# Fewer matmuls on ones at the start, and finer input parts for the first products

## The diff under test

The number of matmuls on ones goes from seven to three. Input part 1 is loaded, split and multiplied in two halves of the tokens, as part 0 was in its load and its high split before; for both parts DVE now makes the low split by halves as well, and PE does all three products of the first half before those of the second. (Before, PE took only the high-by-high products of part 0 by halves.) Parts 2 and 3, loaded as one transfer of 1 MB before, are two transfers of 512 KB, and the fourth forget piece is issued behind part 3, as before. All sums are the same.

```diff
@@ -116,14 +116,14 @@
 V_ALL = 48
 C_IDENT, C_NEGM, C_MASK = 0, 128, 256
 C_ALL = C_MASK + LEVELS * P
-X_PARTS = [(0, 1), (1, 2), (2, 4), (4, 6), (6, 8)]
-X_PART_OF = (0, 1, 2, 2, 3, 3, 4, 4)
+X_PARTS = [(0, 1), (1, 2), (2, 3), (3, 4), (4, 6), (6, 8)]
+X_PART_OF = (0, 1, 2, 3, 4, 4, 5, 5)
 
 SEMS = """
-vec_in ident_in negm_in mask_in xa_in x0_in x1_in x2_in x3_in x4_in f0_in f1_in f2_in f3_in f4_in f5_in
+vec_in ident_in negm_in mask_in xa0_in xa1_in x0_in x1_in x2_in x3_in x4_in x5_in f0_in f1_in f2_in f3_in f4_in f5_in
 raw0_in raw1_in raw2_in raw3_in raw4_in raw5_in raw6_in raw7_in raw8_in raw9_in raw10_in xown_in gfin_in
 f_hi f_lo w_hi w_lo linear_done half_done quarter_done dve_chain act_chain ones_made qz_made rounded
-lb_diff lb_exp x_first x_hi x_lo x_sq_made x_sq norm0_pe r_ready rtok_ready
+lb_diff lb_exp x_first_hi x_first_lo x_hi x_lo x_sq_made x_sq norm0_pe r_ready rtok_ready
 f_left f_sig f_clamped lf_ready f_scan ep_exp kd_ready kdT_pe kdT_done i_left S_pe S_left
 q_left gate_left sig_q sig_g qbT_pe qb_ready qaT_pe qT_ready
 v_left d_ready e_ready qk_ready s_done pred_done qe_ready o_done ms_ready rs_ready ya_ready yaT_pe ya_hi ya_lo
@@ -239,7 +239,7 @@
             return ps[:, b:b + 2, :].rearrange("p a b -> p (a b)")
 
         raw_in = [sem[f"raw{i}_in"] for i in range(11)]
-        x_in = [sem[f"x{i}_in"] for i in range(5)]
+        x_in = [sem[f"x{i}_in"] for i in range(6)]
         f_in = [sem[f"f{i}_in"] for i in range(6)]
 
         def raw_arrived(e, u):
@@ -288,11 +288,12 @@
                 sp_.dma_start(F_raw[:, c0:c1], forget_w[P * c0:P * c1].rearrange("(p c) -> p c", p=P)).then_inc(f_in[i], 16)
 
             for i, (k0, k1) in enumerate(X_PARTS):
-                load_forget(i)
-                if i == 0:
-
-                    sp_.dma_start(x_raw[:, 0, 0:HALF], xT[0, :, 0:HALF]).then_inc(sem["xa_in"], 16)
-                    sp_.dma_start(x_raw[:, 0, HALF:], xT[0, :, HALF:]).then_inc(x_in[0], 16)
+                if i != 3:
+                    load_forget(i - (i > 3))
+                if i < 2:
+
+                    sp_.dma_start(x_raw[:, i, 0:HALF], xT[i, :, 0:HALF]).then_inc(sem[f"xa{i}_in"], 16)
+                    sp_.dma_start(x_raw[:, i, HALF:], xT[i, :, HALF:]).then_inc(x_in[i], 16)
                     continue
                 sp_.dma_start(x_raw[:, k0:k1], xT[k0:k1].rearrange("k p t -> p k t")).then_inc(x_in[i], 16)
             load_forget(5)
@@ -388,24 +389,24 @@
 
 
             pe.wait_ge(sem["ones_made"], 1)
-            for _ in range(7):
+            for _ in range(3):
                 pe.matmul(ps[:, 7, :], ones[:], ones[:, 0:1].broadcast_to([P, HALF]), start=True, stop=True)
 
 
             for k in range(KT - 1):
                 pe.wait_ge(sem["f_hi"], F_PIECE_OF[k] + 1)
-                if k == 0:
-                    pe.wait_ge(sem["x_first"], 1)
-                    for h in range(3):
-                        forget(h, 0, 0, slice(0, 1))
-                pe.wait_ge(sem["x_hi"], k + 1)
-                for n in range(3):
-                    if n == 1:
-                        pe.wait_ge(sem["f_lo"], F_PIECE_OF[k] + 1)
-                    elif n == 2:
-                        pe.wait_ge(sem["x_lo"], k + 1)
-                    for h in range(3):
-                        forget(h, k, n, slice(1, 2) if (k, n) == (0, 0) else slice(0, 2))
+
+                for half in range(2 if k < 2 else 1):
+                    first = k < 2 and half == 0
+                    for n in range(3):
+                        if n == 0:
+                            pe.wait_ge(sem["x_first_hi" if first else "x_hi"], k + 1)
+                        elif n == 1:
+                            pe.wait_ge(sem["f_lo"], F_PIECE_OF[k] + 1)
+                        else:
+                            pe.wait_ge(sem["x_first_lo" if first else "x_lo"], k + 1)
+                        for h in range(3):
+                            forget(h, k, n, slice(half, half + 1) if k < 2 else slice(0, 2))
                 if k == 6:
                     pe.wait_ge(sem["x_sq"], KT - 1)
                     pe.wait_ge(sem["ones_made"], 1)
@@ -897,9 +898,12 @@
                 lo_of(F_lo[:, c0:c1], F_raw[:, c0:c1], F_hi[:, c0:c1]).then_inc(sem["f_lo"], 1)
 
             def input_lo(k):
-                dve.wait_ge(sem["x_hi"], k + 1)
-                dve.scalar_tensor_tensor(X_lo[:, k], x_raw[:, k], vec[:, V_MIX + k:V_MIX + k + 1], X_hi[:, k].bitcast(F32),
-                                         ALU.mult, ALU.subtract).then_inc(sem["x_lo"], 1)
+                for half, cols in enumerate((slice(0, HALF), slice(HALF, T)) if k < 2 else (slice(0, T),)):
+                    first = k < 2 and half == 0
+                    dve.wait_ge(sem["x_first_hi" if first else "x_hi"], k + 1)
+                    dve.scalar_tensor_tensor(X_lo[:, k, cols], x_raw[:, k, cols], vec[:, V_MIX + k:V_MIX + k + 1],
+                                             X_hi[:, k, cols].bitcast(F32), ALU.mult, ALU.subtract)\
+                       .then_inc(sem["x_first_lo" if first else "x_lo"], 1)
 
             def add_square(n):
 
@@ -910,7 +914,6 @@
 
             forget_lo(0)
             dve.wait_ge(sem["vec_in"], 16)
-            dve.wait_ge(sem["x_first"], 1)
             input_lo(0)
             forget_lo(1)
             input_lo(1)
@@ -1411,12 +1414,15 @@
             act.dma_start(vec[:], vecs).then_inc(sem["vec_in"], 16)
             forget_hi(0)
             act.wait_ge(sem["vec_in"], 16)
-            act.wait_ge(sem["xa_in"], 16)
-            f(X_hi[:, 0, 0:HALF], x_raw[:, 0, 0:HALF], scale=vec[:, V_MIX:V_MIX + 1]).then_inc(sem["x_first"], 1)
-            act.wait_ge(x_in[0], 16)
-            f(X_hi[:, 0, HALF:], x_raw[:, 0, HALF:], scale=vec[:, V_MIX:V_MIX + 1]).then_inc(sem["x_hi"], 1)
+            def input_halves_hi(k):
+                act.wait_ge(sem[f"xa{k}_in"], 16)
+                f(X_hi[:, k, 0:HALF], x_raw[:, k, 0:HALF], scale=vec[:, V_MIX + k:V_MIX + k + 1]).then_inc(sem["x_first_hi"], 1)
+                act.wait_ge(x_in[k], 16)
+                f(X_hi[:, k, HALF:], x_raw[:, k, HALF:], scale=vec[:, V_MIX + k:V_MIX + k + 1]).then_inc(sem["x_hi"], 1)
+
+            input_halves_hi(0)
             forget_hi(1)
-            input_hi(1)
+            input_halves_hi(1)
             square(0)
             forget_hi(2)
             input_hi(2)
```

## The computation

```python
def rms_norm(x, gain):
    xf = x.astype(jnp.float32)
    y = xf * lax.rsqrt(jnp.mean(xf * xf, axis=-1, keepdims=True) + EPS)
    return (y * gain.astype(jnp.float32)).astype(x.dtype)

def hgrn2_mixer(q, f_pre, i, g, lb, norm_gain):
    ...
    f = lbf + (1.0 - lbf) * jax.nn.sigmoid(f_pre.astype(f32))
    k = 1.0 - f
    log_f = jnp.log(f)
    ...

def reference(x, mem, g_mix, w_in, ...):
    ...
        h = rms_norm(x, g_mix[l])
        q_a, f_a, i_a, o_a, q_b, k_b, v_b = jnp.split(h @ w_in[l], IN_OFFSETS, axis=-1)
        y_a = hgrn2_mixer(q_a, f_a, i_a, o_a, lb_all[l], g_hgrn[l])
        y_b = stick_breaking_mixer(q_b, k_b, v_b)
    ...
```

## Where the time went without the edit

| | before |
|---|---|
| time, median of 3 runs | 480.25 us (480.23 to 480.29) |
| the profiled execution's own time | 480.37 us |
| span of its slowest core (core 4) | 478.6 us; the other cores 475.0 to 478.3 us |
| granted PE clock, mean by core | 0.993 to 0.999 |
| PE busy | 465.9 us (97%) |
| DVE busy | 331.2 us (69%) |
| ACT busy | 289.8 us (61%) |
| chain of waits, by engine | PE 80%, DMA 8%, DVE 5%, ACT 4%, issue 2% |

### Its profile

How to read it: one execution, slowest core, us unless ns; L and a number is a source line. 1 busy time by engine, 2 the same in 40 slices (tenths; PEclk the granted TensorE clock), 3 DMA queues, 4 the chain that set the end, 5 groups by cost and what they waited for, 6 DMA issues and landing times.

```text
span 478.6 us, 6010 instructions; the slowest of 8 cores (475.0 to 478.6 us)
## 1 busy us (share of the span) xinstructions
PE 465.9 (97%) x2368; PEld 385.9 (81%) x2368; DVE 331.2 (69%) x327; ACT 289.8 (61%) x316; POOL 0.2 (0%) x4
## 2 busy tenths in 40 slices
PE   9999999999999999999999999899999999999995
PEld 4887888888887888888889898688788778888884
DVE  3795975640597777763723777897874799898973
ACT  5875745151645647553543967487566797777744
POOL 0000000000000000000000000000000000000000
PEclk9999999999999999999999999989999999999999
DMA  7945050232042051340228599999999769999901
GB/s 220 332 118 171 2 155 22 88 105 71 22 155 88 1 177 47 130 156 21 88 90 255 181 294 343 339 338 347 338 343 299 264 190 325 340 341 340 365 32 45
DMA packets 14524, 90.66 MB, mean 189 GB/s; under 512 B 1696, under 2 KB 2208, under 8 KB 4512
## 3 DMA queue, kind: packets, MB, share of 16 engines
q1 hardware_dynamic: 13488, 88.35, 55.4%
q10 hardware_dynamic: 1008, 1.93, 1.5%
HBM read 89.74 MB, written 0.52 MB: 189 GB/s over the span
## 4 chain that ended last, share of the span: by engine, by line
PE 80%; DMA 8%; DVE 5%; ACT 4%; issue 2%; SPq 0%; DVEq 0%; ACTq 0%
PE ps L361 43%; PE ps L385 9%; PE ps L348 9%; DMA raw<-weights 8%; PE ps L841 6%; ACT W_hi L1371 2%; DVE W_lo L885 2%; PE ps L392 2%; PE ps L541 2%; PE ps L654 1%; PE ps L590 1%; PE ps L516 1%; DVE sn L1040 1%; PE ps L530 1%; PE ps L766 1%
## 5 line engine op out<-in xcount | busy, mean ns | idle before, releaser
L885 DVE TENSOR_TENSOR W_lo<-raw,W_hi 128x2048 fp32r<-128x2048 f32 x77 | 174.7, 2287 | 59.6 <-ACT W_hi L1371 59.4
L1371 ACT ACTIVATE W_hi<-raw 128x2048 fp32r<-128x2048 f32 x77 | 146.7, 1914 | 45.1 <-PE ps L361 28.1
L361 PE MATMUL ps<-W_hi,X_hi 128*128 128x512 f32 x184 | 73.6, 400 | 0.0
L361 PE MATMUL ps<-W_hi,X_lo 128*128 128x512 f32 x184 | 71.9, 391 | 0.0
L361 PE MATMUL ps<-W_lo,X_hi 128*128 128x512 f32 x184 | 71.6, 389 | 0.0
L361 PEld LDWEIGHTS ps<-W_hi,X_lo 128*128 128x128 f32 x184 | 34.5, 188 | 7.5
L361 PEld LDWEIGHTS ps<-W_hi,X_hi 128*128 128x128 f32 x184 | 34.6, 188 | 6.7 <-issue 0.2
L361 PEld LDWEIGHTS ps<-W_lo,X_hi 128*128 128x128 f32 x184 | 34.6, 188 | 6.6
L361 PE MATMUL ps<-W_hi,x2T_hi 128*128 128x512 f32 x88 | 35.3, 401 | 0.0
L361 PE MATMUL ps<-W_hi,x2T_lo 128*128 128x512 f32 x88 | 34.5, 392 | 0.0
L361 PE MATMUL ps<-W_lo,x2T_hi 128*128 128x512 f32 x88 | 34.3, 390 | 0.0
(11 more groups left out here) (243 smaller groups left out, 847.8 us busy)
## 6 DMA issues: line engine op xcount, KB each, us to landing
raw<-weights SPq DMA_DIRECT2D x78, 1024.0 KB, 15.2
x_raw<-x_t SPq DMA_DIRECT2D x3, 1024.0 KB, 12.9
F_raw<-forget SPq DMA_DIRECT2D x1, 576.0 KB, 14.7
x_raw<-x_t SPq DMA_DIRECT2D x2, 256.0 KB, 5.5
x_raw<-x_t SPq DMA_DIRECT2D x1, 512.0 KB, 7.0
X<-x_own ACTq DMA_DIRECT2D x1, 512.0 KB, 12.5
gfin<-g_final_rows ACTq DMA_DIRECT2D x1, 512.0 KB, 11.0
F_raw<-forget SPq DMA_DIRECT2D x1, 448.0 KB, 17.3
```

Source lines behind the costliest of these rows:

```text
L361: mm = pe.matmul(bank, a(kx + k), w, start=(first and k == 0 and n == 0), stop=(last and k == 3 and n == 2), skip_group_check=True)
L885: dve.tensor_tensor(W_lo[s][:], raw[RAW_SLOT[u]][:], W_hi[s][:].bitcast(F32), ALU.subtract).then_inc(sem["w_lo"], 1)
L1371: return act.activation(dst, src, func, **kw)
```

## A guess before measuring

Until about 50 us PE's own stream was taken to bound core 4, the slowest. 480.25 us minus 2.0 for the earlier start plus 0.3 for supply and cores gave 478.6 us, range 477.5 to 481.0 us.

## Timing with the edit

New time over old: 0.9959, so close to no change.

| | before | after |
|---|---|---|
| time, median | 480.25 us | 478.81 us |
| ratio to before | | 0.9959 (95% interval 0.9944 to 0.9973) |
| the profiled execution's own time | 480.37 us | 479.38 us |
| span of its slowest core | 478.6 us (core 4) | 477.6 us (core 0), 477.1 us (core 4) |
| mean span of its eight cores | 476.95 us | 474.3 us |

The kernel became faster by 1.4 us in the medians, by 2.0 us (0.41%) in the ratio. The eight cores moved by very different amounts. This is the list of cores of the changed kernel: span, and mean granted PE clock.

What follows compares the result with a forecast made beforehand.

Steps and rivals of the forecast that it cites:

- PE starts near 7.5 instead of 9.48, minus 2.0 us: Start of PE's forget matmuls on core 4: with three matmuls on ones, real work starts 2.0 us earlier.
- It has to stay fed; no new gap over 0.3 us: PE on input parts 0 to 2: each part is ready before PE needs it, no new gap over 0.3 us.
- The strongest way to the other side is the clock; 3.3 us, 482 us: Rival at PE's start: idling behind ones slows part 0's 18 matmuls, 3.3 us more, 482 us; slower by over 0.2%: 0.14.
- What follows is started by PE's progress, so the gain should reach the end; 0.3 us off for supply and cores: Behind the forget matmuls: later stages, weight stream too, follow PE, so gain reaches end; 0.3 us off for supply, cores.

## Afterwards

### Why the prediction was right

**Main cause.** The kernel is faster (0.9959 of the time before, interval 0.9944 to 0.9973) because PE no longer multiplies ones while real work lies ready. On the slowest core of before the ones end at 6.1 us instead of running up to the forget products, the first forget product starts at 7.66 instead of 9.48 us, and the first value product at 54.89 instead of 57.07 us. That the number of matmuls on ones carries this was shown by putting seven back with all else changed: 1.0006 of the time before, so no gain. With five the ratio was 0.9968. But fewer ones were not enough: with three and the old input parts the kernel took 0.9989 of the time before (interval 0.9973 to 1.0004), which can't be told from no gain. The gain needs both the earlier start and the finer parts.

**"PE starts near 7.5 instead of 9.48, minus 2.0 us": right.** The slowest core of before (core 4) started at 7.66 us and was 2.18 us earlier at its first value product.

**"It has to stay fed; no new gap over 0.3 us": right for the changed kernel, in part by luck.** In its profile no core has such a gap once its forget products run. But the prediction said that part 2 (the third of the eight input parts) would be ready in time even inside the transfer of 1 MB, and so gave the finer parts no weight. On a core that starts at 5.5 to 6 us this is wrong. With three on ones, parts 0 and 1 by halves and the transfer of 1 MB kept, three cores that started at 5.6 to 6.4 us had gaps of 0.84, 0.92 and 2.15 us in front of part 2; for the last of them ACT began it only at 15.79 us. The same reasoning would have given 478.6 us for three on ones with none of the finer parts, and that kernel took 0.9989 of the time before, some 479.7 us, with no gain shown. That the change held both parts is the luck in the number.

**"The strongest way to the other side is the clock; 3.3 us, 482 us": right in kind, wrong in size and in reach.** It does happen: in the changed kernel's profiled execution one core of eight idled 2.49 us behind the ones and then ran at half clock. It cost 1.71 us and not 3.3, because the clock came back while part 0 was still being multiplied, and the prediction had charged all 18 matmuls of it; and it hit one core and not the one that the prediction followed. The other cores idled 0 to 1.56 us and kept the clock. But a fall on one core is enough: that core was the slowest of the eight (477.6 us), though only 0.5 us behind the next. With the old parts and three on ones the two slowest cores of the profiled execution had idled 2.06 and 2.42 us and fallen to 0.50, and the slowest core's mean clock was 0.991 in the median of the executions, against 0.995 for the kernel before. That fits a fall on that core in most of them, but the mean also counts falls near 308 us, so it is not shown.

**"What follows is started by PE's progress, so the gain should reach the end; 0.3 us off for supply and cores": right in size, by luck.** The 0.3 us was not worked out from any row. The fall of the clock on one core (1.71 us) and the pace of the later stages (421.5 against 420.6 us on the slowest cores) are both larger. From the first value product to the products of the HGRN2 state (L654 before, L655 after), 199.3 us later, nothing is lost: on core 4 these began at 256.4 us before and at 254.2 us now. Behind that comes a stretch, 280 to 340 us, in which weights stream at 0.98 to 1.00 of the DMA engines (333 to 347 GB/s on the slowest cores before and after). How long a core takes for all that is left goes with its lead over its neighbour. Taking cores 0 and 1, 2 and 3, 4 and 5, 6 and 7 as pairs, in the profiles of all eight kernels (31 pairs), the time from the first value product to the end was

| lead of the earlier core | pairs | earlier core | later core |
|---|---|---|---|
| under 0.5 us | 15 | 420.5 us | 421.3 us |
| 0.5 to 1.3 us | 8 | 419.3 us | 421.6 us |
| over 1.3 us | 8 | 419.3 us | 421.4 us |

These are means; single later cores lie between 420.1 and 423.3 us. With a lead the earlier core is 1.2 us faster; the later one stays near 421.4 us on average, and it is mostly the one that the metric reads. So on average the start's gain reaches the end on the slow core about one for one, and the additional gain of the fast cores (down to 471.5 us) is worth nothing: the mean span fell by 2.6 us and the slowest by 1.0 in the profiled executions. "HBM Reference" of the Trainium skill (section "Specifications (TRN2)") states that the two cores of a pair share an HBM stack's bandwidth, about 358 GB/s each with both streaming. The rates here agree with it; that sharing is what favours the earlier core was not tested.

**What stays open.** In the profiles of kernels with part 1 loaded whole, ACT began the first half of part 0 at 7.0 us or later on 6 of 24 cores; with part 1 in halves on 3 of 40. That would fit a rarer fall of the clock in the changed kernel, but it is too few cores to call it shown. Open too is how much each of the two finer parts brings: with three on ones, parts 0 and 1 by halves of the tokens alone gave 0.9985 and the split of parts 2 and 3 alone 0.9976, both together 0.9959, and the intervals of the last two overlap. Nor do the runs settle whether three or five matmuls on ones are better (0.9959 and 0.9968).

### What to carry to other kernels

Matmuls that only keep PE busy are worth having here, but not past the arrival of the data: with none and with seven of them the kernel took 1.0001 and 1.0006 of the time before, with three and five 0.9959 and 0.9968. Each one too many delays real work by its own length. With three, a core whose first input came late idled behind them, and behind such gaps of 2.0 to 2.5 us it lost another 1.7 us at half clock, five times in the profiles. Whoever starts a stage earlier should look whether its later inputs come earlier too; here the early start alone gave 0.1%, within its noise, and with finer transfers 0.4%. Judge such a change over all cores and several executions, not by the one core of the page: the core that ended last was once the one that started last and once one of the first.

### What the runs showed of the hardware

Six falls of the clock were seen in the first 27 us of the eight profiles, and each lost 1.70 or 1.71 us, whatever the kernel. The idle times of PE just before them were 1.99, 2.06, 2.15, 2.21, 2.42 and 2.49 us. After the shorter gaps in that stretch, up to 1.85 us, the clock stayed.

The length of the gap alone doesn't decide it. Most cores have another gap of about 2 us near 308 us, which ends when DVE has made `mg`. In the kernel before it was 2.12 us on core 1 and 2.12 us on core 2; core 1 fell (0.53 and 0.62 in the four us from 310 us), core 2 kept 1.00. Without matmuls on ones core 0 fell there behind 1.92 us, and with parts 0 and 1 by halves core 1 kept its clock behind 2.46 us. This second fall is in the mean clocks too. It shows in core 4 before and not in core 0 after (stretch, then for PE, weight loads, DVE, ACT and POOL the busy time, then clock, DMA share, GB/s):

```profile
300.00:320.00 20.00, 17.74 (x75) 13.92 (x74) 18.38 (x18) 12.99 (x11) 0.00 (x0) 0.91 0.99 337
300.00:320.00 20.00, 17.62 (x81) 14.00 (x80) 18.81 (x18) 13.12 (x11) 0.00 (x0) 1.00 1.00 339
```

The granted clock of the rows reads 1.00 in the first microseconds even where the matmuls are slow. With no matmuls on ones, core 1 ran three products in 1.28 us from 7 to 11 us, nearly twice the later 0.68, under a row that says 1.00:

```profile
10.00:11.00 1.00, 1.00 (x4) 1.00 1.27 359
12.00:13.00 1.00, 1.00 (x6) 1.00 1.02 352
```

So the first slow stretch has to be read from the spacing of the matmuls, and only a later fall from the clock.

The first input half landed at very different times on the eight cores of one execution: ACT began it between 4.34 and 7.30 us in the changed kernel.
